# One loop over passes per expert in place of a skipped further block, in a mixture-of-experts decoder layer

**Trace summary.** How to read it: one execution, slowest core, us unless ns; L and a number is a source line. 1 busy time by engine, 2 the same in 40 slices (tenths; PEclk the granted TensorE clock), 3 DMA queues, 4 the chain that set the end, 5 groups by cost and what they waited for, 6 DMA issues and landing times.

```text
span 1549.6 us, 27985 instructions
## 1 busy us (share of the span) xinstructions
PE 1280.9 (83%) x10761; PEld 700.5 (45%) x10762; DVE 387.5 (25%) x785; ACT 252.5 (16%) x578; POOL 211.6 (14%) x446
## 2 busy tenths in 40 slices
PE   7997879998894989877689975978968787897984
PEld 5785656776563344333234422433433342343431
DVE  1134534114427212211112211112211121121215
ACT  1234433012205011010001100001100010010102
POOL 2000000000004122121112111111121111121111
PEclk9999999999997999988899988889998798998997
DMA  8326367333775878999998999999999999999992
GB/s 282 119 76 220 109 214 253 126 118 123 261 295 215 327 317 340 407 413 416 392 369 360 401 401 372 391 402 374 368 402 396 370 415 384 360 358 398 417 414 110
DMA packets 117258, 483.68 MB, mean 312 GB/s; under 512 B 7962, under 2 KB 40898, under 8 KB 84098
## 3 DMA queue, kind: packets, MB, share of 16 engines
q1 hardware_dynamic: 115378, 475.43, 78.5%
q0 software_dynamic: 1664, 5.53, 1.1%
q10 hardware_dynamic: 48, 0.13, 0.0%
HBM read 475.42 MB, written 5.64 MB: 310 GB/s over the span
## 4 chain that ended last, share of the span: by engine, by line
PE 77%; issue 14%; DVE 6%; ACT 2%; DMA 1%; POOL 0%; SPq 0%; DVEq 0%; ACTq 0%; POOLq 0%; PEldq 0%
PE bank L1010 27%; PE bank L519 12%; PE bank L1038 7%; PE bank L979 5%; PE bank L1042 5%; PE bank L528 4%; PE bank L967 3%; PE bank L509 2%; PE bank L1003 2%; PE bank L970 1%; PE bank L1021 1%; PE bank L1025 1%; PE bank L833 1%; ACT area L1372 1%; DMA ring<-in_w_mo 1%
## 5 line engine op out<-in xcount | busy, mean ns | idle before, releaser
L1010 PE MATMUL bank<-ring,area 128*32 128x256 f32 (+1 forms) x2688 | 314.6, 477 | 9.6 <-issue 9.6
L2248 DVE TENSOR_SCALAR area<-bank 128x256 f32<-128x256 f32 (+1 forms) x37 | 20.0, 540 | 830.8 <-PE bank L1010 830.8
L1010 PEld LDWEIGHTS bank<-ring,area 128*32 128x32 f32 (+1 forms) x2688 | 135.4, 127 | 191.9 <-issue 155.1
L1372 ACT ACTIVATE area<-bank 128x512 f32<-128x512 f32 (+7 forms) x317 | 132.9, 440 | 407.6 <-PE bank L1038 104.3
L519 PE MATMUL bank<-ring 128*128 128x288 f32 x640 | 162.0, 411 | 7.9 <-PE bank L519 4.3
L519 PEld LDWEIGHTS bank<-ring 128*128 128x128 f32 x640 | 121.3, 191 | 46.7 <-issue 13.2
L1003 PE MATMUL bank<-area 96*32 96x256 bf16 (+1 forms) x232 | 26.1, 373 | 138.0 <-issue 138.0
L1010 PE MATMUL bank<-area 128*32 128x256 f32 (+1 forms) x1024 | 116.6, 491 | 24.9 <-issue 24.9
L1716 ACT ACTIVATE area<-area 128x256 f32<-128x256 f32 (+1 forms) x37 | 18.8, 509 | 612.5 <-DVE area L2248 612.5
L2234 DVE TENSOR_TENSOR area<-area,bank 128x512 f32<-128x512 f32 (+1 forms) x190 | 116.5, 677 | 4.7 <-PE bank L967 4.7
L1038 PE MATMUL bank<-ring,area 128*64 128x512 f32 x512 | 113.4, 595 | 0.0
(11 more groups left out here) (214 smaller groups left out, 1067.9 us busy)
## 6 DMA issues: line engine op xcount, KB each, us to landing
ring<-in_w_gu SPq DMA_DIRECT2D x192, 1024.0 KB, 9.1
ring<-in_w_down SPq DMA_DIRECT2D x96, 1024.0 KB, 14.1
area<-in_w_gu SPq DMA_DIRECT2D x64, 1024.0 KB, 13.2
area<-in_w_down SPq DMA_DIRECT2D x32, 1024.0 KB, 11.9
ring<-in_w_in SPq DMA_DIRECT2D x12, 1024.0 KB, 10.1
ring<-in_w_mkv SPq DMA_DIRECT2D x8, 1024.0 KB, 10.6
ring<-in_cache_k SPq DMA_DIRECT2D x16, 512.0 KB, 5.1
ring<-in_cache_v SPq DMA_DIRECT2D x16, 512.0 KB, 6.2
```

The lines of the kernel that those rows point to most:

```text
L1010: last = pe.matmul(bank[1 + j][kind * t:kind * t + kind, 0:width], xgT[:, k, 0:kind], w[:, D * j + width * t:D * j + width * t + width], s ...
L1372: return act.activation(out, in_, ACT.Copy, scale=scale)
```

**Starting point.**

| | us |
|---|---|
| median of 3 runs | 1550.59 (1545.4 to 1550.94) |
| profiled execution | 1551.34 |
| its span, first to last instruction | 1549.6 |
| TensorE busy (matmuls) in the span | 1280.9 (83%) |
| transfers, mean rate over the span | 310 GB/s read |
| mean granted TensorE clock | 0.923 of 2.4 GHz |

**Task.**

```python
logits = h @ w_router + b_router
top_val, top_e = lax.top_k(logits, 4)
gates = softmax(top_val)
# for each expert e, for the tokens that chose it:
gate, up = split(x @ w_gu[e] + b_gu[e], 2)          # w_gu[e]: 1024 x 2048
gate, up = minimum(gate, 7), clip(up, -7, 7)
act = (up + 1) * gate * sigmoid(1.702 * gate)
out[token] += gate_of_token * (act @ w_down[e] + b_down[e])   # w_down[e]: 1024 x 1024
y = layer_norm(2 ** 0.25 * tok + out)
```

**Modification.** Each expert is now a loop over its passes on every engine, all with the same number of seats and all giving their slots back. The number of passes is at least one and is loaded from `passes_at`; a pass over a wide expert has 64 seats, so that a wide expert with 65 to 128 tokens has two wide passes where it had a narrow one and a wide one. There is no test ahead of the loop. The first four experts have 64 seats each (`FIRST`). TensorE's loop over groups is written out for all groups, with the loops over passes in it. SP counts: it adds the passes of the expert whose slots come next to `passes_done` and waits for that many passes; `chunk_used` starts at 10, so that only the last pass of an expert frees its slots. The last pass gathers once more, for which POOL gives one more `sel_ready`. DVE's table of counts is computed with one instruction more (1 is added), POOL always takes the seat numbers from `iota`, and SP waits for one slot instead of four before the last norm's rows.

```diff
 KINDS = (64, 32, 64, 32)
-FURTHER = 32
-MORE_MAX = 8
+FIRST = (64, 64, 64, 64)
+NARROW = 32
+PASS_MAX = -(-T // NARROW)
...
+            pe.sem_inc(chunk_used, CHUNKS_E - 2)
             gather(0)
...
-                    if release and k < KB - 1:
+                    if k < KB - 1:
                         last.then_inc(chunk_used, 1)
...
-                if not last_block:
-                    pe.wait_ge(added, n * 5 + 3)
-                    gather(n + 1)
+                pe.wait_ge(added, n * 5 + 3)
+                gather(n + 1)
...
-            def further_blocks(group, q, counts):
-                more = pe.value_load(counts[0:1, bass.ds(group * GROUP + q, 1)], min_val=0, max_val=MORE_MAX)
-                with pe.If(more > 0):
-                    with pe.Fori(0, more):
-                        expert_block(group, q, False, FURTHER)
+            def expert(group, q, kind):
+                passes = pe.value_load(passes_at[0:1, group * GROUP + q:group * GROUP + q + 1], min_val=1, max_val=-(-T // kind))
+                with pe.Fori(0, passes):
+                    expert_pass(group, q, kind)
 
             for q in range(GROUP):
-                further_blocks(0, q, nextra)
-                expert_block(0, q, True, KINDS[q])
+                expert(0, q, FIRST[q])
             pe.wait_ge(order_ready, 1)
-            last_group = NE // GROUP - 1
-            with pe.Fori(1, last_group) as group:
+            for group in range(1, NE // GROUP):
                 for q in range(GROUP):
-                    further_blocks(group, q, nextra_at)
-                    expert_block(group, q, True, KINDS[q])
-            for q in range(GROUP):
-                further_blocks(last_group, q, nextra_at)
-                expert_block(last_group, q, True, KINDS[q], last_block=(q == GROUP - 1))
+                    expert(group, q, KINDS[q])
...
+            sp.wait_ge(route_ready, 2)
+            passes_done = sp.alloc_register("sp_passes")
+            sp.reg_mov(passes_done, 0)
+
-            def slot_free(e, j):
+            def slot_free(j, n):
                 if j == KB - 1:
-                    sp.wait_ge(gu_used, e + 1)
+                    sp.wait_ge(gu_used, n)
                 elif j == CHUNKS_E - 1:
-                    sp.wait_ge(dn_used, e + 1)
+                    sp.wait_ge(dn_used, n)
                 else:
-                    sp.wait_ge(chunk_used, e * (CHUNKS_E - 2) + (j + 1 if j < KB else j))
+                    sp.wait_ge(chunk_used, n * (CHUNKS_E - 2) + (j + 1 if j < KB else j))
+
+            def enter(at):
+                sp.reg_add(passes_done, passes_done, sp.value_load(passes_at[0:1, at], min_val=1, max_val=PASS_MAX))
...
-                    slot_free(group * GROUP + before, j)
+                    if j == 0:
+                        enter(bass.ds(group * GROUP + before, 1))
+                    slot_free(j, sp.snap(passes_done))
                     chunk(e, i)
-            for j in range(KB, CHUNKS_E):
-                slot_free(NE - 2, j)
+            slot_free(KB, sp.snap(passes_done))
...
-                if first_slot is None:
-                    pool.tensor_copy(slots_now, C("slot2" if kind == CAP else "slot4")).then_inc(pool_step, 1)
-                else:
-                    pool.tensor_copy(slots_now.rearrange("p (a b) -> p a b", a=4),
-                                     C("iota")[:, bass.ds(first_slot, FURTHER)].rearrange("p (a b) -> p a b", a=1).broadcast_to([P, 4, FURTHER])).then_inc(pool_step, 1)
+                pool.tensor_copy(slots_now.rearrange("p (a b) -> p a b", a=P // kind),
+                                 C("iota")[:, bass.ds(first_slot, kind)].rearrange("p (a b) -> p a b", a=1).broadcast_to([P, P // kind, kind])).then_inc(pool_step, 1)
...
+            pool.wait_ge(picked, pool.snap(blocks_done) + 1)
+            pool.sem_inc(sel_ready, 1)
...
+            both = area[0:1, 16640:16640 + 2 * NE]
+            step(dve.tensor_scalar(both, both, 1.0, None, ALU.add))
             settle()
```

More of the change, by code:

```diff
@@ L74 @@
                   ("strict_add", 128), ("new_causal", 64), ("new_strict", 64), ("new_strict_add", 64),
-                  ("tri", 128), ("one", 128), ("one1024", 128), ("one512", 128), ("slot2", 128), ("slot4", 128), ("iota", 320), ("eye3", 32),
+                  ("tri", 128), ("one", 128), ("one1024", 128), ("one512", 128), ("iota", 320), ("eye3", 32),
                   ("zero", 1), ("seat", 28)):
@@ L123, in const_table @@
     put("one512", np.full((P, P), 1 / 512))
-    put("slot2", np.tile(np.arange(CAP), 2)[None, :].repeat(P, 0))
-    put("slot4", np.tile(np.arange(FURTHER), 4)[None, :].repeat(P, 0))
     put("eye3", np.tile(np.eye(32), (3, 1)))
@@ L995, in chunk_arrived, with expert_pass @@
                 return chunk_slot(i)
-            def expert_block(group, q, release, kind, last_block=False):
+            def expert_pass(group, q, kind):
                 n = pe.snap(blocks_done)
@@ L1043, in expert_block @@
                                                  w[:, r, 512 * h:512 * h + 512], start=(i == 0), stop=(i == 3))
-                    if release and i < 3:
+                    if i < 3:
                         last.then_inc(chunk_used, 1)
@@ L1326, in expert_block, with expert @@
                 pool.reg_add(blocks_done, blocks_done, 1)
[L1328 to L1333, removed]
+            def expert(e, at, kind):
+                passes = pool.value_load(passes_at[0:1, bass.ds(at, 1)], min_val=1, max_val=-(-T // kind))
+                with pool.Fori(0, passes) as i:
+                    expert_pass(e, kind, i * kind)
             with pool.Fori(0, GROUP // 2) as pair:
                 for i in range(2):
-                    expert(pair * 2 + i, nextra, pair * 2 + i, KINDS[i])
+                    expert(pair * 2 + i, pair * 2 + i, FIRST[i])
             pool.wait_ge(order_ready, 1)
@@ L1723, in expert_block, with expert @@
                 last.then_inc(selT_ready, 1)
-                if not last_block:
-                    gathered(n + 1)
+                gathered(n + 1)
                 act.wait_ge(down_done, n + 1)
-                if release:
-                    act.sem_inc(dn_used, 1)
+                act.sem_inc(dn_used, 1)
                 copy(y_s, bank[4][:, :]).then_inc(y_ready, 1)
                 act.reg_add(blocks_done, blocks_done, 1)
[L1732 to L1736, removed]
+            def expert(e, kind):
+                passes = act.value_load(passes_at[0:1, bass.ds(e, 1)], min_val=1, max_val=-(-T // kind))
+                with act.Fori(0, passes):
+                    expert_pass(kind)
             for e in range(GROUP):
-                further_blocks(e, nextra)
-                expert_block(True, KINDS[e])
+                expert(e, FIRST[e])
             act.wait_ge(order_ready, 1)
-            with act.Fori(GROUP // 2, NE // 2 - 1) as pair:
+            with act.Fori(GROUP // 2, NE // 2) as pair:
                 for i in range(2):
-                    further_blocks(pair * 2 + i, nextra_at)
-                    expert_block(True, KINDS[i])
-            for e in (NE - 2, NE - 1):
-                further_blocks(e, nextra_at)
-                expert_block(True, KINDS[e % GROUP], last_block=(e == NE - 1))
+                    expert(pair * 2 + i, KINDS[i])
             load_table(ACT.Sqrt)
@@ L2212, in _ @@
             by_kind = [t.rearrange("p (a b) c -> p a b c", b=2) for t in (who_s, cmp_s)]
-            for b, more in ((0, more_wide), (1, more_narrow)):
+            for b, more in ((0, passes_wide), (1, passes_narrow)):
                 step(dve.tensor_tensor(by_kind[0][:, :, b], by_kind[1][:, :, b],
@@ L2218, in _ @@
             settle()
-            step(copy(nextra_at[0:1, GROUP:NE], val))
+            step(copy(passes_at[0:1, GROUP:NE], val))
             settle()
@@ L2257, in expert_block, with expert @@
                 dve.reg_add(blocks_done, blocks_done, 1)
-            def expert(e, counts, kind):
-                more = dve.value_load(counts[0:1, bass.ds(e, 1)], min_val=0, max_val=MORE_MAX)
-                with dve.If(more > 0):
-                    with dve.Fori(0, more):
-                        expert_block(False, FURTHER)
-                expert_block(True, kind)
+            def expert(e, kind):
+                passes = dve.value_load(passes_at[0:1, bass.ds(e, 1)], min_val=1, max_val=-(-T // kind))
+                with dve.Fori(0, passes):
+                    expert_pass(kind)
             for e in range(GROUP):
-                expert(e, nextra, KINDS[e])
+                expert(e, FIRST[e])
             with dve.Fori(GROUP // 2, NE // 2) as pair:
                 for i in range(2):
-                    expert(pair * 2 + i, nextra_at, KINDS[i])
+                    expert(pair * 2 + i, KINDS[i])
             n = dve.snap(blocks_done)
```

38 lines of the change are left out of this document (20 added, 18 removed).

**Predicted.** TensorE's taken jumps bound the kernel, weight transfers close behind. Transfers end at 1438 us, plus 15 of holes: 1453; plus 1.5, 23.1 and 1.5: span 1479, 1481 with the profiled execution's margin, stated as 1482; range 1460 to 1522.

**After the run.** The kernel now needs 4.8% less time.

| | before | after |
|---|---|---|
| median of 4 runs, us | 1550.76 (1545.4 to 1553.78) | 1475.61 (1472.76 to 1477.87) |
| profiled execution, its span | 1551.34, 1549.6 | 1476.61, 1474.8 |
| TensorE busy in the span | 1280.9 (83%) | 1291.9 (88%) |
| mean granted TensorE clock | 0.923 | 0.960 |

The ratio of the times is 0.9518, with a 95% interval of 0.9486 to 0.955: the change saves 75 us. The forecast of 1482 us lies 6 us above the measured median.

A forecast was written before the change was run, and what follows sets the result against it.

The forecast's parts named there:

- mostly in narrow passes: Sign of being right: TensorE's issue waits give way to waits for the ring's DMAs, mostly in narrow passes.
- Jumps: TensorE's expert loop: 27 skips and the group turns go, taking away 172 us but for three backward jumps.
- for three backward jumps: Heavy experts, between their two passes: TensorE still jumps back, 6.1 us each; issue falls to some 20 us at three places.
- Fetches of the straight code: TensorE's written-out passes: some 60 instruction fetches, taken to cost nothing.
- the rival for straight code: TensorE's written-out passes: 4.4 us at each of 60 fetches, in all 1610 us; chance 0.02.
- the rival of 400 GB/s: Weight queue: half of today's holes come from the queue itself, mean 400 GB/s, 35 us more, 1517 us; chance 0.20.
- The rate: Weight transfers, chunks 16 to 383: 385.9 MB at 415 GB/s need 929.9 us, in at about 1438; bounds 425 and 405.
- The heavy experts: Three experts with two wide passes: queue holes of 5 us each, between 0 and 10, 15 us in all.
- The rival with the kept jump: Heavy experts: the backward jump stays inside what TensorE holds, holes shrink to nothing, 1467 us; chance 0.18.
- The first group: First four experts at 64 seats: four wide passes take 113 us of TensorE where 131 were spent.
- Start and end: TensorE's experts start at 501.4 us; after the last chunk, matmuls 1.5, then 23.1 to the end, 1.5 for the combine.
- The clock: Rival: TensorE, waiting for each chunk, falls to 1.2 GHz; at a granted clock of 0.75, 1618 us; chance 0.05.

**Why the prediction was right, and where it was off.**

*The bound.* Right. Jumps held TensorE, and behind them lay the weights; when only the turns were taken out the queue already ran at 409 GB/s. With half-empty chunks the changed kernel ended at 1346 us, and the forecast's own end of TensorE, 1319 and about 25 of tail, was 1344. The sign "mostly in narrow passes" came by half: 38.0 of 78.7 us.

*Jumps.* Right in what goes: 35 passes, and all of the 172 us of the earlier trace rows gone. Wrong in what stays: "for three backward jumps" I expected some 20 us of issue, and none is there. The backward jump of a pass took 0.22 to 0.23 us. The term was taken from the turn of the earlier trace rows, which went over four experts, the nearest row and the wrong one. The Trainium skill, "Runtime: NRT & Kernel Launch", section "Instruction fetch mechanics", gives TensorE a memory of 2048 instructions; the runs agree in kind, with 0.22 us over a pass, 1120 and 1500 records and 6.0 over 1890 and more, though 1890 is less than 2048. The same section calls this memory two blocks of 256 instructions in which a branch may land; by that the jumps over 1120 and 1500 records would have stalled, and they didn't.

*Fetches of the straight code.* I worked out some 60 and "put these at nothing". 56 came between the 17th chunk and the last, and TensorE never waited for one. But the profile counts their packets on the same 16 DMA engines, and once the transfers were the bound they seem to have been no longer free: 7.2 us away from the holes and the first group, 12.7 with all intervals of the table above. Their cover was read from TensorE's gapless rows, which say nothing of the queue, nor of denser code: with two and three gathers TensorE waited 15.7 and 39.1 us for fetches, the mechanism of the rival for straight code at a smaller size. That rival looked at stalls of TensorE alone, and the rival of 400 GB/s, which does name fetches among the packets, put far more on them than the 411 of the long stretch bears out.

*The rate.* Forecast 415 GB/s and 929.9 us for 368 chunks. In unbroken slices it is 415 to 418, as the earlier trace rows, and 368 chunks at 2.51 us are 924 us, 6 less. From the 17th chunk's landing at 510.9 us the other 367 take 921, and the excess of 17.7 makes 939: the last landed at 1449.7. Forecast 1453.

*The heavy experts.* Forecast 15 us for three, between 0 and 30. The three dips of the slices stand at them; the 24 chunks that come behind each heavy expert's own took 2.5, 2.5 and 2.1 us too long, 7 in all, fetches included. That the sum held to 6 us is in part luck: this term was too large by 8 us and the one of the rate by 6, while some 10 us of delay elsewhere, most of it in intervals with a fetch, were left out. The rival with the kept jump had the mechanism right; its 1467 is missed by that delay and by the 7 us of holes that stayed.

*SP.* Right: with the sum over passes that SP now forms the queue still ran at 415 to 418 GB/s. Its waits for slots, which answer to the earlier trace rows:

```profile
SPq L1105 <- PE bank L1009: 98.3, 45, 16.5
...
SPq L1105 <- PE bank L1036: 69.0, 24, 7.9
```

They are 98.3 us in 45 waits for gate/up matmuls, where 429.5 in 123 stood. A gate/up chunk of the ring lands 19.3 us after its issue in the middle, 9.1 before: the queue ahead of the chunk is about twice as long.

*The first group.* I booked it as 18 us of TensorE's own time and as nothing in the sum, since transfers bind. It was worth 11: the narrow version has a second pass in the stretch where the queue has no spare.

*Start and end.* The first pass began at 503.7 us, not at 501.4; from the last chunk's landing to the end of the span it took 25.1, and 26.1 were forecast (1.5, 23.1 and 1.5).

*The clock.* The rival fell: 0.96 in the long stretch, with 79 waits for the ring, 13 of 1.3 to 1.5 us, nearly all in narrow passes, and most of the others 0.5 to 0.7. But its mechanism shows in small: TensorE was granted 1.2 GHz in each of the seven narrow passes that waited for chunks (from 700.2 to 707.0 us in the one shown, from the fourth wait of 1.4 us on), 54 us in all of 830, and in none of the seven others. The Trainium skill, "TensorE: Matmul & The Clock Gate", section "HAM oscillation — how this bites in real kernels", describes tiles that start cold after each wait for data; its waits are 3 to 5 us. This trace, with 1.4 us in narrow passes, doesn't show every tile so: the clock fell in the midst of a pass, in its second or a later wait, and came back within 3.4 to 10.2 us.

*What I misjudged behind the prediction.* The parts don't add up, and I expected them to more than they do. The turns alone were worth 37 us, the rest of the change 39; in the changed kernel putting the turns back costs between nothing and 4. The wide first group was worth nothing before and 11 after. And the spare 130 us of TensorE were there in part alone: one gather more cost 23 us and left 38 us of waits for chunks; two more used up every wait and brought 39 us of waits for code.

**What to carry to other kernels.**

Cost the removal of a stall only down to the next bound, and read where that bound is from a stretch in which the stall is absent: here 83 us of unbroken transfers gave the end within 1%. Once the transfers bind, ask of everything else what it does to the queue, not to its own engine: a hole of 10 us in the first group cost 11, instruction fetches perhaps 7 to 13, while 6 us jumps that took the place of waits for chunks cost next to nothing. Spare time of an engine counts only where it lies, and the buffers (16 slots for 12 chunks) carry little of it elsewhere; denser straight code may also wait for its own fetches, so look for "issue" before the added work is called hidden.

**What the runs showed of the hardware that was not expected.**

- A backward jump of TensorE took 0.22 us over up to some 1500 records and 6.0 to 6.7 us over 1890 or more; among backward jumps the size decides.
- A skip forward over one block cost 6 us (5.4 to 7.2; the first of a run 3.5 and 3.8), though it is about 550 records, fewer than those 1500. So direction matters too.
- Straight code kept TensorE supplied with one gather a pass (72 matmuls in 2.27 us), but not with two or three on end: 8 and 24 waits of 0.8 to 2.7 us, each ended 1.2 to 1.6 us after a fetch of 16 KB.
- Fetches of 16 KB went with a delay of a saturated queue: 43 of them with 7.2 us away from any hole, where 187 chunks without one lost 0.3.
- A chunk of 1 MiB took 2.56 us in rows of 4 KB and 2.487 in rows of 8 KB.
